# Attention's turned probabilities copied by two engines, with the convolution's norm, w_out and x placed elsewhere

## What was changed

ScalarE copies the turned chunks of the first head of each pair and VectorE, after its normalising, those of the second head, each with a semaphore of its own. STAT goes from 18 to 12, so each part of the layer norm runs six steps earlier, ScalarE makes a convolution product in each step until none is left, and the reciprocal over 1024 elements becomes two over 512 with steps between them. `w_out` is loaded in three parts: the attention half after 16 steps, most of the convolution half after 28, its last 128 rows after 32; TensorE reads these last rows last. x is loaded ahead of the router's parameters, and the first addition of x on VectorE stands ahead of the wait for them. TensorE's two branches on causality become one, which holds the projections twice. CONV_BESIDE changes only for the form that does not run here. Left out of the diff: the declarations of the new semaphores, and the projections' unchanged body.

```diff
@@ -53,10 +53,10 @@
 CONV_FIRST, CONV_PER_ROTATION = {False: 0, True: 4}, {False: (0, 0), True: (4, 3)}
-CONV_BESIDE = {False: 4, True: 1}
+CONV_BESIDE = {False: 5, True: 1}
 SECOND_PRODUCTS = (1, 1, 2)
 STEPS = NT * PAIRS
-STAT = 18
+STAT = 12
 P_RING = 4
@@ -352,6 +353,18 @@
             return [(e, k0, min(TURNS_PER_BANK, tiles - k0)) for e in range(2) for k0 in range(0, tiles, TURNS_PER_BANK)]
+
+        def copied(c, causal):
+
+            i = next(i for i in range(STEPS) if chunks_through(i, causal) > c)
+            first = chunks_through(i - 1, causal)
+            e = chunks_of(i, causal)[c - first][0]
+            own = [chunks_of(j, causal)[n][0] == e for j in range(i + 1) for n in range(len(chunks_of(j, causal)))]
+            return e, sum(own[:c + 1])
+
+        def copied_through(i, causal):
+
+            return chunks_through(i, causal) // 2
 
@@ -578,6 +591,9 @@
         def moe_sync(sp):
+            sp.wait_ge(s_pv, STEPS)
+            for t in range(3):
+                sp.dma_start(x_again[t], x_t[t]).then_inc(s_xr[t], 16)
             with nc.allow_non_contiguous_dma(reason="small parameters"):
@@ -592,11 +608,8 @@
                     sp.dma_start(dst, src).then_inc(s_par, 16)
-                sp.wait_ge(s_pv, STEPS)
                 sp.dma_start(gain2, norm_ffn_g[0].partition_broadcast(P)).then_inc(s_par, 16)
                 sp.dma_start(gainf, norm_final_g.partition_broadcast(P)).then_inc(s_par, 16)
-            for t in range(3):
-                sp.dma_start(x_again[t], x_t[t]).then_inc(s_xr[t], 16)
             sp.dma_start(bias_gu_rows, b_gate_up[0].rearrange("e (j p) -> e j p", p=P)).then_inc(s_bias, 16)
@@ -842,10 +855,12 @@
                         pe.wait_ge(s_uo, CC * (1 + t // 4))
+                    if t == 0:
+                        pe.wait_ge(s_woutc, 32)
                     for n in range(2):
-                        for k in range(CC):
+                        for k in reversed(range(CC)):
                             last = nc.tensor.matmul(wo_banks(t)[:, n, :], mix(k, t), wout[:, k, 512 * n:512 * n + 512],
-                                                    start=False, stop=(k == CC - 1))
+                                                    start=False, stop=(k == 0))
                     last.then_inc(s_wo, 1)
@@ -1038,11 +1053,6 @@
 
-            dve.wait_ge(s_par, 16 * N_PAR)
-            V.tensor_tensor(w_rt, w_rt, gain_cols.unsqueeze(2).to_broadcast([P, KD, NE]), ALU.mult).then_inc(s_wrt, 1)
-            link(V.memset(onesb, 1.0))
-            link(V.tensor_copy(upperb, upper))
-            link(V.tensor_copy(tokb, tok))
             for t in range(NT):
@@ -1050,6 +1060,12 @@
                                 x_again[t % 3].rearrange("p (f g c) -> p f g c", g=4, c=32), ALU.add).then_inc(s_h2, 1)
+                if t == 0:
+                    dve.wait_ge(s_par, 16 * N_PAR)
+                    V.tensor_tensor(w_rt, w_rt, gain_cols.unsqueeze(2).to_broadcast([P, KD, NE]), ALU.mult).then_inc(s_wrt, 1)
+                    link(V.memset(onesb, 1.0))
+                    link(V.tensor_copy(upperb, upper))
+                    link(V.tensor_copy(tokb, tok))
                 dve.wait_ge(s_h2, t + 1)
@@ -1321,9 +1337,14 @@
 
-            sp.wait_ge(s_mx, NT * HEADS)
+            wout_src = w_out[0].rearrange("(k p) n -> p k n", p=P)
+            sp.wait_ge(s_mx, 2 * PAIRS * (NT - CC))
             sp.wait_ge(s_dconv, 16 * (TAPS - 1))
-            sp.dma_start(wout, w_out[0].rearrange("(k p) n -> p k n", p=P)).then_inc(s_wout, 16)
+            sp.dma_start(wout[:, CC:KD, :], wout_src[:, CC:KD, :]).then_inc(s_wout, 16)
+            sp.wait_ge(s_mx, 2 * PAIRS * (NT - 1))
+            sp.dma_start(wout[:, 1:CC, :], wout_src[:, 1:CC, :]).then_inc(s_woutc, 16)
+            sp.wait_ge(s_mx, 2 * PAIRS * NT)
+            sp.dma_start(wout[:, 0:1, :], wout_src[:, 0:1, :]).then_inc(s_woutc, 16)
             moe_sync(sp)
@@ -1486,13 +1507,15 @@
                     for n, (e, k0, k) in enumerate(chunks_of(i, causal)):
+                        if e:
+                            continue
                         c = chunks_through(i - 1, causal) + n
                         act.wait_ge(s_pt, c + 1)
                         if n == 0 and i >= 2:
                             act.wait_ge(s_pv, i - 1)
                         nc.scalar.activation(turned_p[i % 2][:, e, k0:k0 + k, :],
                                              ps[:, 4 + c % 2, 0:P * k].rearrange("p (a b) -> p a b", b=P), ACT.Copy
-                                             ).then_inc(s_ptc, 1)
+                                             ).then_inc(s_ptc[0], 1)
 
@@ -1522,8 +1545,7 @@
                         exponentials(i)
-                    if i % 2 == 0:
-                        next(second_rest, None)
+                    next(second_rest, None)
                     if i == STAT + 3:
@@ -1607,32 +1629,32 @@
                             if n == len(parts) - 1:
                                 mm.then_inc(s_idx, 1)
 
-            either(pe, causal_flag, index_products)
-
-            pe.wait_ge(s_w["gate"], 16)
...
-            pe.wait_ge(s_ident, 1)
+            def projections():
+
+                pe.wait_ge(s_w["gate"], 16)
...
+                        turn4(J_K + r, lambda a: rot[r % 2][:, a * P:a * P + P])
+                pe.wait_ge(s_ident, 1)
 
             def attention(causal):
 
@@ -1661,7 +1683,8 @@
                         if c >= 2:
-                            pe.wait_ge(s_ptc, c - 1)
+                            copier, done = copied(c - 2, causal)
+                            pe.wait_ge(s_ptc[copier], done)
                         for a in range(k):
@@ -1670,7 +1693,8 @@
                     t, pair = tile_of(i), i % PAIRS
-                    pe.wait_ge(s_ptc, chunks_through(i, causal))
+                    pe.wait_ge(s_ptc[0], copied_through(i, causal))
+                    pe.wait_ge(s_ptc[1], copied_through(i, causal))
                     if pair == 0 and i:
@@ -1712,7 +1736,12 @@
 
-            either(pe, causal_flag, attention)
+            def index_to_attention(causal):
+                index_products(causal)
+                projections()
+                attention(causal)
+
+            either(pe, causal_flag, index_to_attention)
             moe_tensor(pe)
@@ -1998,6 +2027,18 @@
 
+                def copy_turned(i):
+
+                    for n, (e, k0, k) in enumerate(chunks_of(i, causal)):
+                        if e == 0:
+                            continue
+                        c = chunks_through(i - 1, causal) + n
+                        dve.wait_ge(s_pt, c + 1)
+                        if k0 == 0 and i >= 2:
+                            dve.wait_ge(s_pv, i - 1)
+                        V.tensor_copy(turned_p[i % 2][:, e, k0:k0 + k, :],
+                                      ps[:, 4 + c % 2, 0:P * k].rearrange("p (a b) -> p a b", b=P)).then_inc(s_ptc[1], 1)
+
                 def centre(n):
@@ -2007,9 +2048,10 @@
                     dve.wait_ge(s_cstd, 1)
-                    flat_std = lrstd.rearrange("p a b -> p (a b)")
-                    link(V.reciprocal(flat_std, flat_std))
                     for i in range(2 * CC):
+                        if i % CC == 0:
+                            link(V.reciprocal(lrstd[:, i // CC, :], lrstd[:, i // CC, :]))
+                            yield
                         link(V.tensor_tensor(conv_view(i), conv_view(i), lrstd[:, i // CC, :], ALU.mult))
@@ -2017,11 +2059,13 @@
                 scaled = scale_channels()
-                for i in range(STEPS + 1):
+                for i in range(STEPS + 2):
                     if i < STEPS:
                         maxima(i)
-                    if i >= 1:
+                    if 1 <= i <= STEPS:
                         normalise(i - 1)
+                    if i >= 2:
+                        copy_turned(i - 2)
                     if i == 0:
```

More of the change, by code:

```diff
@@ L250, in build @@
         s_pt = sem("probs_turned")
-        s_ptc = sem("turned_probs_copied")
+        s_ptc = [sem("turned_first_heads_copied"), sem("turned_second_heads_copied")]
         s_pv = sem("pair_weighed")
@@ L269, in build @@
         s_ident = sem("identity_bf16")
-        s_wout = sem("w_out_loaded")
+        s_wout = sem("w_out_of_attention_loaded")
+        s_woutc = sem("w_out_of_convolution_loaded")
         s_kis = sem("eps_ready")
@@ L1635, in _ @@
-            pe.wait_ge(s_ident, 1)
+            def projections():
+                pe.wait_ge(s_w["gate"], 16)
+                pe.wait_ge(s_w["val"], 16)
+                pe.wait_ge(s_raw, U_V)
+                pe.wait_ge(s_relu, NT * HEADS)
+                for i in range(2 * CC):
+                    m, n = i // 2, i % 2
+                    if i >= 2:
+                        pe.wait_ge(s_gluc, 2 * (i - 1))
+                    for w, bank in ((wbuf[1], 4 + i % 2), (wbuf[0], i % 2)):
+                        for k in range(KD):
```

(14 more changed lines are left out.)

## The computation

```python
hn = rmsnorm(h, norm_mix_g[l])
proj = hn @ w_in[l]
glu_val, glu_gate, q, k, v, qi, ki, wi = jnp.split(proj, cuts, axis=-1)
u = glu_val * jax.nn.sigmoid(glu_gate)
u = causal_depthwise_conv(u, conv_w[l], conv_b[l])
u = jax.nn.silu(layernorm(u, conv_norm_g[l], conv_norm_b[l]))
...
wi = wi * (IDX_HEADS ** -0.5 * IDX_DIM ** -0.5)
a = dsa_attention(q, k, v, qi, ki, wi, positions)
h = h + jnp.concatenate([u, a], axis=-1) @ w_out[l]
h = h + moe_ffn(rmsnorm(h, norm_ffn_g[l]), w_router[l], b_router[l], w_gate_up[l],
                b_gate_up[l], w_down[l], b_down[l])
```

## Baseline

| | us |
|---|---|
| median of 3 runs | 2405.3 (2404.76 to 2405.35) |
| the profiled execution | 2405.2 |
| its span | 2403.4 |
| TensorE busy | 2267.3 (94%) |
| VectorE busy | 1180.7 (49%) |
| ScalarE busy | 579.4 (24%) |
| TensorE in the chain that ended last | 86% |
| VectorE in that chain | 9% |

### Its profile

The page is one execution under the profiler, slowest core; times in us unless marked ns, Lnnn a source line. Parts: engine busy times, 40 slices in busy tenths (PEclk is TensorE's granted clock), DMA queues, the critical chain, the costliest instruction groups (busy, mean ns, idle before and its releaser), DMA issues.

```text
span 2403.4 us, 39001 instructions
## 1 busy us (share of the span) xinstructions
PE 2267.3 (94%) x15618; PEld 1917.9 (80%) x15618; DVE 1180.7 (49%) x2973; ACT 579.4 (24%) x1221; POOL 564.3 (23%) x532
## 2 busy tenths in 40 slices
PE   7899999889698899999999999999999999999992
PEld 5434444465354898999999999999999999999992
DVE  6499999865534445334333433433334333343333
ACT  4268812386311111111111111111111111111112
POOL 0003512210000233323322322323223222232310
PEclk9899999899799899999999999999999999999996
DMA  6110105531421998898998988879879788796833
GB/s 184 36 36 1 71 0 88 94 59 25 143 98 73 360 363 297 307 326 304 314 311 290 319 302 308 313 270 321 288 271 326 265 305 302 254 329 241 296 129 150
DMA packets 237983, 526.84 MB, mean 219 GB/s; under 512 B 35200, under 2 KB 39680, under 8 KB 237760
## 3 DMA queue, kind: packets, MB, share of 16 engines
q1 hardware_dynamic: 207888, 449.07, 53.9%
q0 software_dynamic: 29904, 75.14, 10.8%
HBM read 474.48 MB, written 33.95 MB: 212 GB/s over the span
## 4 chain that ended last, share of the span: by engine, by line
PE 86%; DVE 9%; ACT 3%; issue 2%; DMA 1%; DVEq 0%; SPq 0%; ACTq 0%
PE ps L917 42%; PE ps L925 21%; PE ps L1566 7%; PE ps L1622 5%; PE ps L838 2%; PE ps L847 2%; DVE arena L1865 2%; PE ps L1652 1%; PE ps L1666 1%; PE ps L881 1%; PE ps L1679 1%; PE ps L1687 1%; ACT arena L1493 1%; DMA arena<-in_w_out 1%; DVE arena L1261 1%
## 5 line engine op out<-in xcount | busy, mean ns | idle before, releaser
L917 PE MATMUL ps<-arena 128*128 128x128 f32 (+8 forms) x8192 | 1032.6, 288 | 3.9 <-issue 3.9
L917 PEld LDWEIGHTS ps<-arena 128*128 128x128 f32 x8192 | 1015.7, 191 | 9.2 <-issue 4.0
L925 PE MATMUL ps<-arena 128*128 128x128 f32 (+8 forms) x4096 | 508.9, 286 | 0.0
L925 PEld LDWEIGHTS ps<-arena 128*128 128x128 f32 x4096 | 505.9, 191 | 0.0
L1160 DVE TENSOR_SCALAR arena<-ps,arena 128x128 f32<-128x128 f32 (+8 forms) x256 | 93.8, 367 | 560.7 <-PE ps L917 560.5
L684 POOL DMA_INDIRECT h_scratch<-arena x151 | 162.9, 1079 | 828.4 <-DVE arena L1151 797.7
L752 ACT ACTIVATE arena<-arena 128x128 f32<-128x128 f32 (+8 forms) x256 | 82.6, 323 | 957.3 <-DVE arena L1160 957.3
L1566 PE MATMUL ps<-arena 128*128 128x512 f32 (+1 forms) x640 | 239.5, 532 | 3.7 <-DVE arena L297 2.5
L1144 DVE STREAM_TRANSPOSE arena<-arena 128x320 f32<-128x320 f32 (+2 forms) x128 | 62.7, 491 | 338.2 <-ACT arena L761 337.6
L666 POOL DMA_INDIRECT arena<-xn_scratch,arena x151 | 144.7, 958 | 326.1 <-DVE arena L1002 228.4
L1566 PEld LDWEIGHTS ps<-arena 128*128 128x128 f32 x640 | 110.5, 192 | 118.2 <-issue 112.9
(11 more groups left out here) (283 smaller groups left out, 1758.0 us busy)
## 6 DMA issues: line engine op xcount, KB each, us to landing
arena<-in_w_gate_up SPq DMA_DIRECT2D x126, 2048.0 KB, 14.6
arena<-in_w_down SPq DMA_DIRECT2D x32, 4096.0 KB, 16.0
arena<-arena POOLq DMA_DIRECT2D x30, 512.0 KB, 5.0
arena<-in_w_in SPq DMA_DIRECT2D x6, 2048.0 KB, 8.1
arena<-in_x SPq DMA_DIRECT2D x16, 512.0 KB, 6.3
xn_scratch<-arena SPq DMA_DIRECT2D x9, 512.0 KB, 2.6
h_scratch<-arena SPq DMA_DIRECT2D x9, 512.0 KB, 3.6
arena<-in_w_out SPq DMA_DIRECT2D x1, 4096.0 KB, 12.9
```

Of the source, the lines that this page charges most:

```text
L917: last = nc.tensor.matmul(ps[:, j % 3, a * CAP:a * CAP + w], w_gu[j // 4][:, k, a, c:c + P], xgT[:, k, 0:w], start=(k == 0), stop=(k == KD ...
L925: return nc.tensor.matmul(ps[:, 3 + f % 4, 0:w], w_dn[it.down][:, k, P * f:P * f + P], hT[:, k, 0:w], start=(k == 0), stop=(k == FJ - 1))
```

## Measured

The kernel needs nearly the same time, 0.33% less.

The changed kernel takes 2398.66 us (median of 8 runs, 2395.65 to 2399.98) against 2405.45 us for the kernel before on the same chips: a ratio of 0.9967, with a 95% interval of 0.9958 to 0.9977. It is faster by about 0.33%, or 8 us by the ratio and 6.8 us by the medians, where 22 us had been forecast. The profiled execution took 2398.16 us, its span 2396.0 us.

What follows compares the result with a forecast made beforehand. Between about 470 and 650 us, each microsecond saved should shift the end by one; attention's tail, with TensorE waiting behind VectorE's reciprocal, was the largest term. 9 + 7.6 + 1.5 + 3 + 1 = 22 us gives 2383 us, between 2374 and 2393.

Steps and rivals of the forecast that it cites:

- the tail of attention: End of attention: halving the reciprocal and moving it and the scaling six steps earlier, where VectorE has room, gains 9 us.
- the copies: Attention's middle steps: moving half the copies to VectorE balances it with ScalarE and wins TensorE's idle time, 3 us.
- the clock: First w_out product group, 9.59 us against 7.03 at full clock: a shorter idle before it gives back about 1.5 us.
- The load of w_out: First w_out product: its 7.59 us wait for the load goes, as the attention half loads after sixteen steps; 7.6 us.
- The branches: TensorE's branches: merging them may add a gain of about 1 us.
- The rival that the prediction named: Attention's 32 steps: VectorE's copies delay each next turning about 0.8 us; with the convolution's sums, 2411 us; slower 0.03.

## Looking back

### Why the prediction was right in its direction and wrong by 15 us

The prediction said 22 us, in five terms. The measured change is 6.8 us by the medians. Its main cause is the removed wait for `w_out`, 6.8 us. Three terms failed: the tail of attention, forecast at 9 us, gave 0.4; the copies, forecast to give 3 us, cost about 2; the clock, forecast to give 1.5 us, gave nothing clear of chance. The direction was right because of the one term on the load.

**The load of w_out: 7.6 us forecast, 6.8 came.** The mechanism was right. The load used to start when the last step's maxima were there, since it takes the place of the masks, and TensorE waited 7.59 us for it. Loading the attention half after sixteen steps removes that wait. The kernel before with only the loads of `w_out` and x placed anew took 2398.88 us, a ratio of 0.9973 (0.9964 to 0.9982) to the kernel before, against 2398.66 us and 0.9967 (0.9958 to 0.9977) for the whole change. TensorE started on `w_out` 6.63 instead of 13.44 us after the last step's first maxima, 6.8 us earlier, with attention's steps untouched. This is the main cause of the measured gain. It is 0.8 us short of the forecast because TensorE then waits 0.79 us for the last copy.

**The tail of attention: 9 us forecast, 0.4 came.** This step failed. The prediction saw a 6.55 us reciprocal with TensorE waiting behind it, and said that six steps earlier VectorE had room. It gave no row for that room. The kernel before does show some: from 584 to 602 us VectorE was busy 10.28 of 18 us, and two of the norm's four sums on TensorE fell into the same stretch:

```profile
584.00:602.00 18.00, 16.63 (x109) 9.12 (x106) 10.28 (x44) 10.55 (x33) 0.00 (x0) 1.00 0.00 1
```

```profile
584.87 3.67 PE L1687 MATMUL ps<-arena 128*128 128x512 f32 x8 [0.48 <-DVE arena L2005]
...
593.66 3.70 PE L1687 MATMUL ps<-arena 128*128 128x512 f32 x8 [0.63 <-ACT arena L1512]
```

That room was there because TensorE, busy 16.63 of the 18 us, made the norm's sums in these steps, 3.7 us each. The constant that moves the scaling moves the sums six steps forward as well; the scaling needs their results, so they cannot stay behind it. They left the steps into which the scaling came. In the changed kernel three more sums fall into steps 13 to 20, which TensorE already paced, and lengthen them from 33.31 to 45.37 us:

```profile
535.32:580.69 45.37, 40.58 (x282) 23.57 (x281) 28.75 (x77) 21.35 (x50) 0.00 (x0) 1.00 0.15 50
```

Then the scaling fills VectorE for 32.07 of 33 us (584 to 617 us). Steps 20 to 31 shrink from 50.29 to 41.92 us, and that and the shorter end behind step 31 only pay back what the sums took. With all copies on ScalarE, attention from step 5 to `w_out` takes 133.78 us with the early norm and 134.16 with the late one: moving the norm is worth 0.4 us. Leaving out the two reciprocals, 6.7 us of VectorE's work, shortened steps 22 to 31 by 5.6 us, from 35.97 to 30.37, which shows that VectorE set the pace where its work had been moved; TensorE's granted clock rose from 0.72 to 0.84 in the same stretch, and its share of the 5.6 us is not separated.

**The copies: 3 us forecast in the middle steps; they gave nothing there and cost about 2 us later.** This step failed too. The prediction held that balancing ScalarE and VectorE would win back part of TensorE's idle time. ScalarE's busy time did fall, from 18.66 to 11.33 us in 24 us of the middle steps, and the pace stayed: steps 5 to 13 took 43.93 us with the copies split and 43.84 before. With more than 512 keys each head has two chunks, and the chunks alternate between two banks of PSUM, so TensorE's third chunk waits for the copy of the first, and that copy is ScalarE's in both kernels. TensorE's wait ahead of that chunk is the same, first before, then after (timelines, the turning of probabilities over 768 keys):

```profile
538.74 0.85 PE L1666 MATMUL ps<-arena 128*128 128x128 f32 x6 [0.56 <-ACT arena L1493]
```

```profile
531.60 0.85 PE L1689 MATMUL ps<-arena 128*128 128x128 f32 x6 [0.56 <-ACT arena L1516]
```

This is TensorE's one wait in each of these steps of about 5 us: between 519 and 543 us of the kernel before it comes four times, 0.56, 0.70, 0.56 and 0.56 us, and that is all of the 2.38 us in which TensorE is idle there. It is the latency of one copy, and splitting the copies by head moves other ones. This is read from the rows; no run splits the copies so that another engine makes the first or the second sooner. Where VectorE is the bound, the copies add to it: taking them back to ScalarE shortened the stretch from step 5 to `w_out` by 2.5 us with the early norm and by 1.7 us with the late one. The rival that the prediction named, VectorE's copies holding back the next turning by 0.8 us in every step, did not happen in the steps with many keys: the cost lies after step 20 of 32.

The page "PSUM — Partial Sum Buffer" of the Trainium skill, section "Specifications (TRN2)", says that ScalarE and VectorE can use PSUM side by side at full rate as long as they use different banks. The trace of the kernel before agrees as far as it goes. ScalarE's pair of copies for one head, 512 and 256 elements, took 0.88 us at 534.45 us, with VectorE not reading PSUM, and 0.87 us at 538.00 us, while VectorE read logits out of other banks:

```profile
534.44 1.15 DVE L1999 TENSOR_SCALAR arena<-arena 128x768 f32<-128x768 f32 x2
534.45 0.88 ACT L1493 ACTIVATE arena<-ps 128x512 f32<-128x512 f32 x2 [0.53 <-PE ps L1666]
...
538.00 0.87 ACT L1493 ACTIVATE arena<-ps 128x512 f32<-128x512 f32 x2
538.26 0.82 DVE L1986 CUSTOM_DVE_ANT_0 arena<-ps,arena 128x640 f32<-128x640 f32 x1
```

So access to PSUM from two engines was not what held the copies up.

**The clock: 1.5 us forecast, 0.2 came.** This step failed as well. The first group of products with `w_out` took 9.59 us before and 9.35 after, against 7.03 at full clock. The prediction tied the lower clock to the wait for the load. With only the loads placed anew the wait fell from 7.59 to 0.79 us, and the group took 9.59 us again:

```profile
627.37 9.59 PE L839 MATMUL ps<-arena 128*128 128x512 f32 x16 [0.79 <-ACT arena L1528]
```

TensorE comes out of a tail at a low granted clock, 0.51 before (9.73 of 23 us busy) and 0.67 after (17.74 of 25 us busy, in short pieces), and the group still starts at the lower of the two levels. Even the 0.2 us is not clear of chance: in the other kernels without the wait the group took 8.81 to 9.83 us.

**The branches: about 1 us forecast, not shown in the whole time.** Between the last projection's turning and the first logits the single branch took 2.15 us out. With old copies and norm and the new loads, the kernel took 2396.01 us with the single branch and 2398.88 with two, intervals overlapping, and the projections ahead of it ended 1.3 us later in the trace.

Put together for the two profiled executions, up to TensorE's start on `w_out`: step 0 begins 0.13 us earlier, steps 0 to 5 are 2.15 us shorter, and the stretch from step 5 to `w_out` is 4.62 us shorter (140.88 to 136.26), which is 6.8 for the loads less 2.2 for the copies and the norm together. That makes 6.90 us. Whether the 2.15 us of the first steps belong to the change is open: of the changed kernel's variants, it took 29.27 us with all copies on ScalarE, 27.78 with the norm as before and 27.79 with both, in no order that one part of the change explains. The granted clock over these steps goes with it: 0.80 for 29.27 us, 0.81 in the kernel before for 29.19, 0.91 for 27.78 and 27.79, and 0.99 for 27.04.

### What to carry to other kernels

Before work is moved to steps where an engine looks idle, ask what makes it idle there, and whether that moves along: here the sums on TensorE that gave VectorE its free time went with the work that was to fill it. Handing work from a busy engine to a free one shortens a step only if the wait that ends last is for that work; look at the wait between the two engines (here one copy's latency between two banks) rather than at their busy shares. And a large transfer that waits for a whole buffer to come free is worth splitting by which part comes free first: with x loaded sooner, that edit by itself gave as much as the whole change.

### What was not expected of the hardware

A reciprocal over 512 elements takes 3.35 us on VectorE, where a multiplication of two tensors of 512 takes 0.68 us and a copy out of PSUM 0.68 us: five times as long. Over 1024 elements it took 6.55 us, so splitting it saves nothing in itself. The page "VectorE: DVE Perf Modes" of the Trainium skill, section "First, the fixed hardware budget", explains a reciprocal as an iterative divide with a repeat count of 8; these rows agree that it is several times as dear as a simple operation, at a measured ratio of about 5.

The granted clock in attention's first steps differed between the two traces. Before, TensorE was at half clock from 470 to 475 us; after, it was at full clock:

```profile
470.00:475.00 5.00, 4.82 (x9) 1.96 (x8) 4.91 (x9) 2.88 (x5) 1.20 (x1) 0.50 0.40 70
```

```profile
470.00:475.00 5.00, 3.76 (x17) 1.61 (x16) 4.93 (x10) 4.47 (x8) 1.20 (x1) 1.00 0.57 98
```

The eight logit products of step 2 took 4.93 us at the lower level, before, and 3.12 us at full clock, after:

```profile
470.87 4.93 PE L1652 MATMUL ps<-arena 64*128 64x512 f32 x8 [0.18 <-DVE arena L1986]
```

```profile
469.58 3.12 PE L1674 MATMUL ps<-arena 64*128 64x512 f32 x8 [0.82 <-DVE arena L2015]
```

The idle ahead of the first logits, 3.79 us before and 1.64 after, stands beside this difference. But the kernels with one branch, all with 1.63 or 1.64 us of it, still differ among themselves by 2.2 us over these steps, and one of them, with all copies on ScalarE, ran there at a clock of 0.80. So it is not shown as the cause.
